# Three query-tile loads later in GpSimd's order, and a last stage that loads its inputs in another order

**Profile.** The page is one execution under the profiler, slowest core; times in us unless marked ns, Lnnn a source line. Parts: engine busy times, 40 slices in busy tenths (PEclk is TensorE's granted clock), DMA queues, the critical chain, the costliest instruction groups (busy, mean ns, idle before and its releaser), DMA issues. The chain is left out here.

```text
span 2481.9 us, 36823 instructions
## 1 busy us (share of the span) xinstructions
PE 2231.6 (90%) x15323; PEld 2053.3 (83%) x15323; DVE 833.8 (34%) x1717; ACT 672.6 (27%) x1328; POOL 391.9 (16%) x287
## 2 busy tenths in 40 slices
PE   5998999997789989669998499999999999999798
PEld 5996788886578877568887499999999999998576
DVE  4204660001445644453377511121111112112354
ACT  4211221112556665443332100001100000112344
POOL 0112221112068831000000000001000000102100
PEclk9999999998799999789998699999999999999799
DMA  4213332213000010272231767778777776774321
GB/s 136 99 62 109 136 134 77 83 64 134 13 14 18 22 56 27 62 228 102 102 103 62 261 221 269 248 244 277 267 255 234 257 264 229 276 267 115 100 78 60
DMA packets 175421, 357.87 MB, mean 144 GB/s; under 512 B 9632, under 2 KB 51232, under 8 KB 172960
## 3 DMA queue, kind: packets, MB, share of 16 engines
q1 hardware_dynamic: 154928, 280.75, 32.4%
q0 software_dynamic: 20336, 74.85, 9.7%
HBM read 296.98 MB, written 58.59 MB: 143 GB/s over the span
## 5 line engine op out<-in xcount | busy, mean ns | idle before, releaser
L1861 PE MATMUL ps<-e_x,e_raw 128*128 128x160 f32 x4096 | 563.1, 300 | 1.0 <-DVE e_x L1993 1.0
L1861 PEld LDWEIGHTS ps<-e_x,e_raw 128*128 128x128 f32 x4096 | 559.1, 190 | 1.4 <-DVE e_x L1993 1.4
L1861 PE MATMUL ps<-e_h,e_raw 128*128 128x160 f32 x2048 | 292.7, 299 | 0.0
L1861 PEld LDWEIGHTS ps<-e_h,e_raw 128*128 128x128 f32 x2048 | 281.6, 190 | 0.0
L1152 DVE TENSOR_REDUCE a_stat<-ps 128x1 f32<-128x1024 f32 (+1 forms) x80 | 85.0, 1063 | 329.6 <-PE ps L890 329.6
L1948 ACT ACTIVATE aff_hidden<-ps 128x160 f32<-128x160 f32 x128 | 38.8, 303 | 522.6 <-PE ps L1861 522.6
L600 PE MATMUL ps<-act_hi,w_hi 128*128 128x512 f32 (+1 forms) x600 | 152.3, 362 | 7.5 <-PEq L255 7.5
L909 PEld LDWEIGHTS ps<-v_tok,a_ptr 128*128 128x128 f32 x1088 | 132.0, 196 | 28.6 <-ACT a_ptr L1029 19.5
L600 PE MATMUL ps<-act_lo,w_hi 128*128 128x512 f32 (+1 forms) x600 | 150.3, 359 | 0.0
L909 PE MATMUL ps<-v_tok,a_ptr 128*128 128x64 f32 x1088 | 139.8, 281 | 11.6 <-ACT a_at L1037 7.3
L600 PE MATMUL ps<-act_hi,w_lo 128*128 128x512 f32 (+1 forms) x600 | 149.8, 358 | 0.0
(11 more groups left out here) (301 smaller groups left out, 3702.3 us busy)
## 6 DMA issues: line engine op xcount, KB each, us to landing
e_raw<-in_w_gate_e SPq DMA_DIRECT2D x32, 2048.0 KB, 8.1
e_raw<-in_w_up_e SPq DMA_DIRECT2D x32, 2048.0 KB, 12.2
e_raw<-in_w_down_e SPq DMA_DIRECT2D x32, 2048.0 KB, 9.2
w_raw<-in_w_blk SPq DMA_DIRECT2D x18, 1024.0 KB, 5.0
fm_scratch<-fm_out POOLq DMA_DIRECT2D x25, 640.0 KB, 3.2
early<-fm_scratch SPq DMA_DIRECT2D x80, 128.0 KB, 3.7
tm_scratch<-tm_out POOLq DMA_DIRECT2D x50, 128.0 KB, 2.0
n_x<-in_x SPq DMA_DIRECT2D x10, 512.0 KB, 3.7
```

The source lines that it names most:

```text
L1861: last = pe.matmul(ps[:, bank, 0:CAP], raw[slot][:, k, part * P:(part + 1) * P], src[:, k, :], start=(k == 0), stop=(k == KT - 1))
```

**Old kernel.**

| | before |
|---|---|
| median of 3 runs | 2489.51 us (2483.79 to 2492.62) |
| profiled execution: time / span | 2483.79 us / 2481.9 us |
| PE busy | 2231.6 us, 90% |
| DVE / ACT / POOL busy | 34% / 27% / 16% |

**Reference program.**

```python
def block(qblk):                                  # attention, per head
    s = einsum("bqkgd,bskd->bkgqs", qblk, k) * scale
    p = softmax(s)
    return einsum("bkgqs,bskd->bqkgd", p, v)

def step(S, inp):                                 # GLA, chunks of 64 tokens
    qc, kc, vc, gc = inp
    b = cumsum(gc, axis=2)
    A = einsum("bhtd,bhsd,bhtsd->bhts", qc, kc, exp(where(mask, b_t - b_s, -inf)))
    o = einsum("bhts,bhse->bhte", A, vc) + einsum("bhtd,bhde->bhte", qc * exp(b), S)
    ...

h = rms_norm(x, g_mix); proj = h @ w_in
x = x + (sigmoid(gate_a) * o_attn + sigmoid(gate_l) * o_gla) @ w_out
x = x + expert_choice_ffn(rms_norm(x, g_moe), ...)
x = x + sigmoid(rms_norm(x, g_ple) @ w_ple_gate) * (p @ w_ple_proj)
return rms_norm(x, g_final)
```

**Change tried.** In the attention stage tiles 3, 4 and 5 are loaded after the products of levels 1, 3 and 5, where before they were loaded ahead of the products of levels 0, 2 and 4; tile 6 is loaded after two further products, where before it was ahead of them. In the last stage the sync engine issues the loads of p, the gain and the projection weights first, and then waits for the scatter-adds and loads both x tiles; before, it waited first and the first x tile was the first load. A one-column Sqrt activation at the head of ScalarE's stream, and its semaphore, are gone.

```diff
@@ attention beside GLA, gpsimd
             for l in range(NL):
                 subtract(l + 1)
-                if l % 2 == 0:
+                multiply(l)
+                if l in (1, 3, 5):
                     load_q(3 + l // 2)
-                multiply(l)
-                if l == NL - 1:
-                    load_q(6)
             pool.wait_ge(S["dk_exp"], 1)
             pool.tensor_tensor(flat(kl_[0]), flat(kl_[0]), flat(k), ALU.mult).then_inc(S["dk_kf"], 1)
             pool.tensor_tensor(flat(ql[0]), flat(ql[0]), flat(k), ALU.mult).then_inc(S["dk_kb"], 1)
+            load_q(6)
             pool.wait_ge(S["q_exp"], 1)
@@ stage_ple
-        S = {n: core.sem("l_s_" + n) for n in ("gain_in", "final_gain_in", "root_ready")}
+        S = {n: core.sem("l_s_" + n) for n in ("gain_in", "final_gain_in")}
@@ stage_ple, sync
+            load_p(0, 0)
+            sp.dma_start(g1[:, :], io["g_ple"].partition_broadcast(P)).then_inc(S["gain_in"], 16)
+            split_proj.load(sp, 0)
+            load_p(0, 1)
             sp.wait_ge(tail.added, 16 * E)
-            load_x(0, 0)
-            sp.dma_start(g1[:, :], io["g_ple"].partition_broadcast(P)).then_inc(S["gain_in"], 16)
-            load_p(0, 0)
-            split_proj.load(sp, 0)
-            load_x(0, 1)
-            load_p(0, 1)
+            for b in range(2):
+                load_x(0, b)
@@ stage_ple, scalar
-            act.activation(st[:, 0, 7:8], core.ident[:, 0:1], ACT.Sqrt).then_inc(S["root_ready"], 1)
             walk(norm, turn, gate, skip, close, act.Fori)
```

**Forecast.** The prediction took the attention stage to be bound by TensorE, busy 391 of 454 us. Waits 30, clock 3 and last stage 3 summed to 36 us; it took 2489.5 + 35 = 2524.5 us, range 2510 to 2536.

**Outcome.** The kernel now needs 1.8% more time.

| | before | after |
|---|---|---|
| median of four executions | 2488.72 us | 2536.06 us (2533.91 to 2538.82) |
| median of all thirteen on record | | 2532.35 us (2524.85 to 2538.82) |
| profiled execution: time / span | 2483.79 / 2481.9 us | 2532.35 / 2530.5 us |
| PE busy | 2231.6 us | 2247.8 us |

By the medians of four the kernel after is 47.3 us slower. The ratio, which comes out of all thirteen of its executions, is 1.0175, 95% interval 1.0154 to 1.0197: 43.6 us slower, between 38 and 49 us.

A forecast was written before the change was run, and what follows sets the result against it.

The forecast's parts named there:

- Three waits that add up, about 30 us: Attention: late loads of tiles 3, 4 and 5 stall TensorE by 8, 11.1 and 10.7 us, together 30 us.
- Tile 6 in time: Attention: tile 6's load moves to about 861 us, still in time for unit 48 at about 884.
- Nothing of it comes back: After the attention: no later stage overlaps to give the delay of TensorE's in-order stream back.
- the prediction's way to no slowdown: Stalls only fill ScalarE's and GpSimd's idle time, last stage's early loads win 3 us: about 2487 us; within 0.3%: chance 0.03.
- The lower clock behind the waits, 3 us: Attention: a lower granted clock behind the stalls costs 3 us more, net of what the units catch up.
- The last stage, 3 us: Last stage: first x tile 2 us later plus table load 1 us, together a loss of 3 us.
- issuing ahead of the wait for the scatter-adds: Last stage: gains nothing, as all engines start together at about 2300.3 us, when the block ends.
- the estimated 2: Last stage: the first x tile queues behind the projection weights and comes 2 us later.
- ScalarE's table load for Sqrt: Last stage: the load now falls between the first square and its root, costing 1 us.

**Why the prediction was right in mechanism and direction, and a fifth to a quarter short in size.**

The forecast was 35 us slower, 2524.5 us. The kernel became 43.6 us slower by the ratio over all its executions (38 to 49 by the interval) and 47.3 us by the medians of four, of which the one after, 2536.06 us, lies on the upper edge of the forecast's range (2510 to 2536). The main cause: TensorE stands still three times, 29.4 us in all, because query tiles 3, 4 and 5 are loaded only after GpSimd's products of GLA's levels 1, 3 and 5 and land later than the scores that need them. Only these scores wait for them, the trace of before has no such wait, and the same change of the attention without the one of the last stage took 2531.65 us, with waits of 28.2 us. With these loads issued 5.6 us sooner in that kernel the waits fell to 12.8 us and the time to 2513.76 us. With only the last stage changed it took 2491.99 us, against 2490.97 before. Units below are the 80 steps that the attention walks; the late tiles are first needed in units 24, 32 and 40.

- **Three waits that add up, about 30 us: right.** The prediction set the landing of each load against the start of its score and forecast 8, 11.1 and 10.7 us. The waits were 8.05, 10.65 and 10.69 us. They add up because the engines' GLA work hangs on the unit number, so a wait moves the later loads and the later scores alike: behind the first wait the product ahead of the second load ended 16.8 us later than before (818.97 against 802.18 us).
- **Tile 6 in time: right.** Its load moved to the place behind two further products, and no fourth wait shows.
- **Nothing of it comes back: right.** From unit 79 to the last stage both kernels took 1262 us. That the stalls would only fill idle time that the units already have, the prediction's way to no slowdown, is refuted by the 37.6 us that the stretch from unit 23 to 79 grew.
- **The lower clock behind the waits, 3 us: too small.** This is the step with the largest miss. That stretch grew by 37.6 us, of which 29.4 are waits, so 8.2 us lie beside them. Behind the three waits TensorE ran 18.8 us at 1.2 GHz, where before it ran at 2.4 GHz; at half the speed that can cost up to half of it, 9.4 us (an estimate from these figures). Behind a wait of 10.65 us the score products took 0.63 us where they take 0.39 to 0.40, and the granted clock over that stretch is 0.90 against 0.95. With the waits filled with other products, in the kernel with only the attention changed, the clock stayed at 2.4 GHz and the stretch took 10.5 us less in the trace, though its scores started no sooner; the time fell by 9.7 us by the medians and 6.1 by the means of four executions each, which overlap. The prediction's 3 us was an estimate without a row behind it, net of a catching-up that no row shows. The Trainium skill, TensorE: Matmul & The Clock Gate, section What's actually happening, says that TensorE's clock is gated to 1.2 GHz according to how busy it has been; the trace agrees, with 0.63 us products after idle and 0.39 us without.
- **The last stage, 3 us: too small, with the right parts.** It grew by 4.9 us. Nothing was won by issuing ahead of the wait for the scatter-adds: before, the sync engine's first load stood 0.08 us behind ScalarE's first instruction in the block (2300.32 and 2300.24), so the wait held nothing up. The first x tile queued behind the gain and the projection weights: its square began 10.9 us after the stage's start (2354.87 less 2343.93) where it had been 6.4, 4.5 us later instead of the estimated 2. The estimate named the weights alone; two tiles of p, the gain and the weights, 1.75 MB, are now issued ahead of the first x tile, and no run tells their shares apart. The Trainium skill, DMA: Bandwidth & Descriptors, section Queues, rings and completion order, says that a DMA engine takes the descriptors of a ring in order; the trace agrees, as the first x tile was issued 1.9 us after the weights (2346.74 and 2344.80 us) and its square began at 2354.87 us, behind the landing of the weights at about 2353.2; both x tiles took 8.5 us to land by the median where they took 6.3 before. ScalarE's table load for Sqrt, 1.28 us, which the removed small activation had brought forward into the wait for x, now stands between the first square and its root and costs 1.1 us, as forecast. Of these 5.6 us 4.9 were left at the end of the stage. The Trainium skill, ScalarE: Activation LUTs, section What ACT_TABLE_LOAD costs, has 1283 ns for the load, which the trace confirms, and 1380 ns more for a drain, which it does not show: here the load began 0.02 us after the instruction before it ended, and the root followed 0.01 us after it.
- **What the sum missed.** The waits, the rest of the attention and the last stage make 29.4 + 8.2 + 4.9 = 42.5 us, against 43.6 by the ratio. The forecast's sum was short by the clock (5.2 us) and the last stage (1.9 us), 0.6 too long in the waits, and rounded down by 1 us. The median of all thirteen executions, 2532.35 us, lies 7.9 us above the forecast 2524.5 us, the median of four 11.6.
- **What isn't assigned.** In the two profiled executions another 6.4 us lie ahead of unit 23, all of them ahead of unit 16, where neither kernel has come to a load that the change moves. The profiled execution of before is 4.9 us under its median of 2488.72 us and that of after at its median of thirteen, so much of this looks like which executions were profiled. But from the attention's first score to unit 16, with the same instructions, the two kernels with the attention of before took 118.3 and 114.8 us in their traces and the four with it changed 120.7 to 125.3; with one trace of each it stays open whether a part is an effect of the change.

**What to carry to other kernels.**

A load issued from an engine that also computes is as late as the work ahead of it in that engine's order: compare the end of that work plus the landing time with the start of the first reader, and count the difference once for each tile if the engines' other work moves along. Then price the wait twice, as idle time and as the slower clock that TensorE had here behind every wait of 5.1 us or more, and not behind the one of 2.45 us. Read that second price from how long the clock stays low, as it did not follow the length of the wait here. Before issuing a transfer ahead of a wait, see in the trace whether that wait is what holds the engine; if the block's start does, the order of issue alone decides, and the transfer that heads the chain goes first.

**What the runs showed of the hardware that was not expected.**

- The clock's cost did not shrink with the waits. With only the attention changed, three waits of 28.2 us in all made the units behind the first 38.9 us longer; with the loads 5.6 us sooner, three waits of 12.8 us made them 24.1 us longer: 11 us beside the waits in both. Behind a wait of 2.45 us the clock stayed at full (the next products took 0.39 us), behind waits of 5.23 and 5.10 us it fell to 1.2 GHz as behind those of 6.9 to 10.7 us.
- How long it stayed there did not follow the wait. Behind the waits of 8.05, 10.65 and 10.69 us of the kernel after it was 6.9, 3.6 and 8.4 us, behind the wait of 5.23 us it was 16.8 us, the longest of all. The sums at 1.2 GHz behind the waits, 18.8, 25.5 and 24.7 us in the kernel after, with only the attention changed and with the loads sooner, go with the 8.2, 10.7 and 11.3 us that lie beside the waits, a little under half in each.
- With the waits filled with products that nobody reads, the clock stayed at 2.4 GHz from 753.4 to 950 us, and from unit 40 to 79 the kernel took 197.3 us, close to the 198.2 before, where the same kernel without the filling took 202.2.
